# Conditioning rows turned by plain transposes, their strips added on VectorE

**Profiler page.** How to read it: one execution, slowest core, us unless ns; L and a number is a source line. 1 busy time by engine, 2 the same in 40 slices (tenths; PEclk the granted TensorE clock), 3 DMA queues, 4 the chain that set the end, 5 groups by cost and what they waited for, 6 DMA issues and landing times. The chain is left out here.

```text
span 2367.6 us, 49473 instructions
## 1 busy us (share of the span) xinstructions
PE 2276.2 (96%) x19735; PEld 2012.8 (85%) x19735; DVE 1146.8 (48%) x1899; ACT 956.5 (40%) x1413; POOL 115.8 (5%) x232
## 2 busy tenths in 40 slices
PE   7999899999999999988998999799999999999998
PEld 3889788877878878656666999799999999999998
DVE  4456635344453544434454655654554554544443
ACT  2433424334343443326553433445545545433333
POOL 0000011000000000101000000000100100000000
PEclk8999999999999999969999999999999999999999
DMA  9985556665666656667996555355555555555544
GB/s 344 305 290 149 158 180 187 183 180 182 181 187 189 198 168 197 205 218 248 385 377 231 166 163 161 107 162 167 165 163 168 162 166 166 163 168 161 161 151 127
DMA packets 328072, 461.20 MB, mean 195 GB/s; under 512 B 37368, under 2 KB 221218, under 8 KB 327474
## 3 DMA queue, kind: packets, MB, share of 16 engines
q1 hardware_dynamic: 319693, 450.22, 59.9%
q10 hardware_dynamic: 8215, 8.59, 1.1%
HBM read 442.86 MB, written 15.86 MB: 194 GB/s over the span
## 5 line engine op out<-in xcount | busy, mean ns | idle before, releaser
L963 ACT ACTIVATE whi<-raw 128x1024 fp32r<-128x1024 f32 (+1 forms) x512 | 526.4, 1028 | 892.1 <-PE ps L2033 863.2
L2033 PE MATMUL ps<-hhi,whi 128*128 128x288 f32 x2736 | 832.1, 304 | 10.1 <-DVE hlo L1490 6.4
L2033 PE MATMUL ps<-hhi,wlo 128*128 128x288 f32 x2736 | 807.9, 295 | 0.0
L2033 PE MATMUL ps<-hlo,whi 128*128 128x288 f32 x2736 | 807.3, 295 | 0.0
L1439 DVE TENSOR_TENSOR wlo<-raw,whi 128x1024 fp32r<-128x1024 f32 (+1 forms) x400 | 470.9, 1177 | 626.2 <-ACT whi L963 626.0
L2033 PEld LDWEIGHTS ps<-hhi,whi 128*128 128x128 f32 x2736 | 514.9, 188 | 73.1 <-issue 52.4
L2033 PEld LDWEIGHTS ps<-hlo,whi 128*128 128x128 f32 x2736 | 515.2, 188 | 1.2
L2033 PEld LDWEIGHTS ps<-hhi,wlo 128*128 128x128 f32 x2736 | 514.8, 188 | 0.0
L2033 PE MATMUL ps<-fhi,whi 128*128 128x288 f32 x704 | 208.2, 296 | 2.8 <-DVE wlo L1439 2.8
L2033 PE MATMUL ps<-fhi,wlo 128*128 128x288 f32 x704 | 207.7, 295 | 0.0
L2033 PE MATMUL ps<-flo,whi 128*128 128x288 f32 x704 | 207.3, 294 | 0.0
(11 more groups left out here) (399 smaller groups left out, 2750.6 us busy)
## 6 DMA issues: line engine op xcount, KB each, us to landing
raw<-in_w_up SPq DMA_DIRECT2D x352, 256.0 KB, 2.9
raw<-in_w_ada SPq DMA_DIRECT2D x128, 512.0 KB, 4.8
raw<-in_w_in SPq DMA_DIRECT2D x112, 512.0 KB, 4.6
raw<-in_w_down SPq DMA_DIRECT2D x88, 512.0 KB, 3.9
kpage<-in_cache_v SPq DMA_DIRECT2D x64, 512.0 KB, 5.9
raw<-in_w_in SPq DMA_DIRECT2D x72, 384.0 KB, 5.5
kpage<-in_cache_k SPq DMA_DIRECT2D x40, 512.0 KB, 5.4
ada_d<-in_w_ada SPq DMA_DIRECT2D x32, 512.0 KB, 5.6
```

Source lines behind the costliest of these rows:

```text
L963: return act.activation(o, i, ACT.Copy, **k)
L2033: return pe.matmul(out, lhsT, rhs, start=start, stop=stop, **k)
```

**Timings so far.**

| | before |
|---|---|
| time, median of 3 runs | 2371.23 us (2369.74 to 2371.86) |
| span of the profiled execution | 2367.6 us |
| TensorE products, busy | 2276.2 us (96%) |
| TensorE weight loads, busy | 2012.8 us (85%) |
| VectorE, busy | 1146.8 us (48%) |
| ScalarE, busy | 956.5 us (40%) |
| TensorE products / busy, 60 to 220 us (za) | 1192 / 158.9 of 160 us |
| TensorE products / busy, 220 to 1100 us (mixer and what is around it) | 8395 / 844.9 of 880 us |
| mean granted TensorE clock | 0.980 of full |

**Reference program.**

```python
mod = (jax.nn.silu(c) @ p['w_ada'] + p['b_ada']).reshape(bsz, 6, 1, D_MODEL)
shift1, scale1, gate1, shift2, scale2, gate2 = (mod[:, i] for i in range(6))
h = _rmsnorm(x, p['norm1_g']) * (1 + scale1) + shift1
```

**Change tried.** The constant `sum4` goes. Each of the four products of a turn becomes a transpose of 128 x 128 by the identity, so that the turned bank holds 512 columns instead of 36: for each of four row blocks, four strips of 32 columns. VectorE first reduces over the strips, nine columns of each, into a new tile `adsum`, and then adds the bias from there.

```diff
-    add("sum4", (s % 32 == np.arange(NC)[None, :]) * 1.0)
...
+        adsum = at("adsum", [P, 4, NC], o_adsum)
...
             def ada_cols(g, n, bank):
 
                 dve.wait_ge(ada_turned, n)
-                TTn(mod[:, bass.ds(g * 4, 4), :], pbank(bank)[:, 0:4 * NC].rearrange("p (q c) -> p q c", c=NC),
+                four = pbank(bank).rearrange("p (q x c) -> p q c x", x=4, c=ADA_W)[:, :, 0:NC, :]
+                own(dve.tensor_reduce(adsum[:, :, :], four, AX.X, ALU.add))
+                TTn(mod[:, bass.ds(g * 4, 4), :], adsum[:, :, :],
                     bc(bada[:, bass.ds(g * 4, 4)].unsqueeze(2), [P, 4, NC]), ALU.add).then_inc(ada_in_mod, 1)
...
                 pe.wait_ge(ada_copied, n)
                 for q in range(4):
-                    i = mm(pbank(bank)[:, q * NC:(q + 1) * NC], adr[:, q * P:(q + 1) * P], c("sum4"))
+                    i = pe.transpose(pbank(bank)[:, q * P:(q + 1) * P], adr[:, q * P:(q + 1) * P], ident)
                 i.then_inc(ada_turned, 1)
```

More of the change, by code:

```diff
@@ L176, in build @@
         o += 2 * size(KF * T)
+        o_adsum = o
+        assert base + o_adsum + size(4 * NC) <= nc.sbuf_usable_end
         assert base + o <= nc.sbuf_usable_end, (base + o, nc.sbuf_usable_end)
```

**After the run.** Change in run time: +0.23%.

| | before | after |
|---|---|---|
| time, median of 20 runs each | 2371.28 us | 2376.20 us (2372.31 to 2378.89) |
| ratio to the kernel before | | 1.0023 (95% interval 1.0017 to 1.0029) |
| span of the profiled execution | 2367.6 us | 2377.0 us (its own time 2378.89 us) |
| mean granted TensorE clock of it | 0.980 | 0.975 |

The change makes the kernel slower by 4.9 us in the median. The profiled execution after is the slowest of its twenty, so the 9.4 us between the two profiled spans are more than the median lost. The page's first lines of the kernel after: TensorE loses 96 records (19735 to 19639), VectorE gains 24 instructions (1899 to 1923).

A forecast was written before the change was run, and what follows sets the result against it. TensorE, 96% busy and in order, was taken as the bound; za -2.9, start -0.5, first mixer turns -3.4 and second turns +2.4 us sum to -4.4 us, giving 2367.0 us, range 2361.0 to 2372.0.

The forecast's parts named there:

- A turn takes TensorE 0.48 us less: All 24 turns of conditioning rows: four single-record transposes replace eight weight loads, 0.43 against 0.91 us, 11.5 us in all.
- The reduction costs VectorE 0.34 us: Each turn, ahead of the bias addition: 0.30 us for reducing 144 elements per partition plus 0.04 us to hand over.
- The second turn of a step turns its saving into idle time and brings v_sq 0.34 us later: Eight-step mixer: TensorE already idles for v_sq at the next step, and VectorE reaches v_sq only after this turn's addition.
- +0.34 us in seven steps, +2.4 us: Second turns of the mixer steps: the reduction's time comes on top, a loss of 2.4 us over seven steps.
- The first turns of the steps give back 3.4 us: Eight-step mixer: products after the first turn hide VectorE, so seven steps gain 3.4 us.
- some might go to this wait: Claimed only that some more may go to the wait for raw, 6.3 us before the change; not in the sum.
- The start and stage za give 3.4 us: Six turns in za with TensorE 99% busy, -2.9 us; the turn before, on the starting chain at half clock, -0.5 us.
- The strongest way to the other side: Reduction takes twice the estimate out of PSUM, first turns and za lose their savings: near 2373 us, slower by about 2 us.

The follow-up runs named there:

- both traces of the changed kernel: The profiled execution of the result and one of a later run of the same changed kernel, unaltered: 2374.82 us, ratio 1.0030 to the kernel before.

**Why the prediction was wrong.**

The prediction was 2367.0 us, a gain of 4.4 us; the kernel became slower by 4.9 us (ratio 1.0023, 1.0017 to 1.0029), outside the range of 2361 to 2372 us. Slower by over 0.2% had been given a chance of 0.11.

The main cause is TensorE's clock at the head of the mixer steps. The change lets TensorE run idle for 1.67 instead of 0.85 us there, waiting for `v_sq`, a value that VectorE makes, and in both traces of the changed kernel the granted clock is half (1.2 instead of 2.4 GHz) for some 3.3 us behind it at all six heads looked at. In the first trace that costs 1.5 us a head, at one head 2.8 us, 10.2 us in all; before the change the clock was full at all six. With two useless products put into the idle time, which leave 0.69 us of it and VectorE as it is, the half clock went and the ratio fell from 1.0023 to 1.0003. With only the second turns of the steps put back to the old products the ratio was 0.9995 (0.9981 to 1.0008); with only those turns changed, 1.0031 (1.0020 to 1.0042). (A turn is the four products, now four transposes, that turn one group of conditioning rows; a mixer step has two.) In that last kernel the same stretch of work took 12.0 us at the two heads at full clock and 13.4 to 13.6 us at the four at half clock.

The Trainium skill, "TensorE: Matmul & The Clock Gate", section "HAM oscillation — how this bites in real kernels", describes a loop whose TensorE waits for data in each turn, so that the work behind each wait starts at the low clock. This case's trace agrees in that: 12 heads of 12 at 0.50 to 0.64 in the 4 us behind the wait. The waits drawn in that section are of 3 to 5 us and for a DMA; here 1.67 us of waiting for VectorE were enough.

The clock is not all that was missed. With it kept up by the two added products the ratio was 1.0003 (0.9991 to 1.0015), where the prediction comes to 0.998.

Point by point:

- *A turn takes TensorE 0.48 us less.* Right in the mixer: the stretch between a step's two turns fell from 45.7 to 45.2 us, and a turn by itself from 0.91 to 0.46 us. In stage za, which makes the mixer's inputs, it was 0.36 us: the turns there are 24.26 instead of 24.62 us apart. The Trainium skill, "Perfetto Trace Analysis", section "Transposes", asks for a transpose where a transpose is meant, not a plain product; the trace agrees for TensorE by itself, 0.46 us for a turn's four transposes against 0.91 us for the four products, which also added the strips.
- *The reduction costs VectorE 0.34 us.* Right: 302 ns, and the addition starts 0.34 us after it.
- *The second turn of a step turns its saving into idle time and brings v_sq 0.34 us later.* Right as far as it goes: 0.82 us of additional idle time were foreseen (0.48 + 0.34) and 1.67 - 0.85 = 0.82 us measured.
- *This costs "+0.34 us in seven steps, +2.4 us".* This is the step that failed. It priced the idle time as time alone and left TensorE's clock behind it at full. Measured is 0.34 us plus 1.5 us of half clock at five heads and 2.8 us at one; the six steps between the second and the last took 618.1 instead of 608.0 us in the first trace, 619.0 us in the second.
- *The first turns of the steps give back 3.4 us.* Not seen at the end of the step: with the second turns put back and the first turns new, six steps took 607.2 us against 608.0, not the 2.9 us less that six turns should give. TensorE's busy time fell by 2.25 us there, and its wait for slabs of `w_ada` took 1.4 us of that back. The prediction said that some might go to this wait but put nothing into its sum for it; the sum was too favourable by about 2 us.
- *The start and stage za give 3.4 us.* In the changed kernel's two traces the second mixer step began 3.5 and 5.3 us earlier than before, with one step of the mixer in it. With the same turns at the start and in za it began 4.8 us earlier with two products added, 2.2 us with one and 1.0 us with the second turns put back. So the term is borne out only roughly.
- *The strongest way to the other side*, a reduction of twice the estimate, did not happen; the slowdown came another way. Its sum does not come out either: 0.64 us in seven steps are 4.5 us, which by the prediction's own terms ends near 2375.5 us and not 2373.

Open is why the half clock follows some idle times and not others: it came at 1 of 6 heads behind 1.18 us, at 4 of 6 behind 1.65 us and, in a kernel with the old products whose VectorE was made later, at 1 of 6 behind 1.77 us. Whether the transposes in the turn ahead have a part in it is not shown.

**What to carry to other kernels.**

A saving on a saturated engine is worth nothing just ahead of a wait, and can be worth less than nothing: here 0.46 us saved there became idle time, and behind the longer idle time TensorE's clock fell. Before work is taken off TensorE, look where it next waits and at the granted clock behind that wait; where the clock is still full behind a gap, a longer gap can end that. Work moved to the engine that TensorE waits for delays the awaited value as well. Keeping the new turns only where products follow them took the loss away here (0.9995, 0.9981 to 1.0008) but brought no gain clear of the noise; moving the reduction behind the awaited value was not run.

**What the hardware showed.**

Idle times of 0.69 to 0.86 us left the granted clock at 1.00 at 18 heads of 18, in three kernels; behind 1.65 and 1.67 us it was half at 16 heads of 18. Two added fp32 products made the changed kernel faster by 0.2%: the clock stayed full in front of work that takes nearly twice as long without it (the two products with v_sq took 0.75 us at full clock and 1.33 us at half). In the dense stretches at full clock an fp32 product of nine columns took two weight loads and held TensorE for 0.23 us (0.91 us for four), twice as long as a transpose of 128 columns by the identity, which took one (0.46 us for four).
